# Splitting two weight units of the attention's output projection on GpSimd

## The chip, the cores and the metric

One core of a Trainium2 chip runs the whole kernel in one launch. The metric is the device time of one execution in microseconds (us), the median of three runs.

## The reference, cut to what matters

The model is a trunk of two layers over 256 tokens of width 1024. The change sits at the end of the second layer's attention, in its output projection:

```python
def nsa_attention(h, w_qg, w_o, k_cmp, v_cmp, k_slc, v_slc, k_win, v_win):
    ...
    o = lax.map(query_block, jnp.arange(t // Q_BLOCK))
    o = jnp.moveaxis(o, 0, 1).reshape(b, t, NSA_Q_W).astype(h.dtype)
    return o @ w_o          # [256, 1024] @ [1024, 1024], float32
```

## The kernel before

Every float32 product is made of three products of a rounded type, so each weight unit (128 partitions x 2048 numbers, 1 MB) is split first: `w_hi` is the rounded copy of `w_raw`, and `w_lo` is `w_raw` minus `w_hi`. In nearly all stages ScalarE (ACT) writes `w_hi` and VectorE (DVE) writes `w_lo`, each in one instruction per unit, while TensorE (PE) multiplies with the unit before. The projection, stage `wo`, has four units; units 0 and 1 are split during the attention loop, which goes over pairs of heads, p = 1 to 7. Because that loop already uses ACT (exponentials, copies of transposed probabilities) and DVE (maxima, scaling by 1/sum and gate), the two units are cut in quarters of 512 columns, one quarter in most iterations. PE runs its instructions in program order: scores of the next pair, transposes of this pair, output of the pair before; after the loop it waits for `lo_done` of unit 0 and goes on with the projection. A unit may be split once its data has landed and the unit that used the same slot has been multiplied (`unit_done`); the next load into a raw buffer waits for `lo_done`. GpSimd (POOL) makes constants and issues small transfers at the start, and issues a few more later.

Of the kernel before, what the change touches and what calls it, by code (L numbers as in the profile page):

```python
# [30 lines left out]
ALU = mybir.AluOpType  # L31
# [6 lines left out]
U0 = {}  # L38
# [30 lines left out]
def build(nc, x, p, mix_pre_norm, mix_post_norm, ffn_pre_norm, ffn_post_norm, gdn_w_in, gdn_conv_w, gdn_a_log,  # L69
          gdn_dt_bias, gdn_o_norm, gdn_w_out, kv_norm, kv_w, cmp_pos, cmp_w1, cmp_w2, nsa_w_qg, nsa_w_o,  # L70
          ffn_w_in, ffn_w_out, ple_w_in, ple_w_gate, out):
    with ExitStack() as ctx:
# [188 lines left out]
        def cargs(v):  # L261
            return (ACT.Copy,) if v == 0 else ()

        def odd(ap, b):
            return ap.rearrange("p h (m e b) -> p h m e b", e=2, b=b)[:, :, :, 1, :]

# [133 lines left out]
        @block.gpsimd  # L400
        def _(pool):
            g = nc.gpsimd
            def small_transfers():

                pool.wait_ge(landed[0], 16)
                pool.wait_ge(landed[1], 32)
                pool.wait_ge(ring[3], 32)
                pool.dma_start(wba[:, :, :], win[:, :, 6144:6176]).then_inc(S["small_in"], 16)
                pool.dma_start(wgt[:, :, :], wqg[:, :, 1024:1072]).then_inc(S["small_in"], 16)
                pool.dma_start(dtb[:, :], gdn_dt_bias[0].partition_broadcast(P)).then_inc(S["small_in"], 16)  # L410
                pool.dma_start(alog[:, :], gdn_a_log[0].partition_broadcast(P)).then_inc(S["small_in"], 16)
                for d in range(2):
                    pool.dma_start(w2k[:, :, d, :], cmp_w2[0].rearrange("(c p) n -> p c n", p=P)).then_inc(S["small_in"], 16)
                pool.dma_start(w2v[:, :, :], cmp_w2[1].rearrange("(c p) n -> p c n", p=P)).then_inc(S["small_in"], 16)
                for i in range(2):
                    pool.dma_start(ptok[:, i], p[i, 0].rearrange("(a p) d -> p a d", p=P)).then_inc(S["small_in"], 16)
                for n, row in ((0, mix_post_norm[0]), (1, ffn_post_norm[0])):
                    pool.dma_start(pgain[:, n, :], row.partition_broadcast(P)).then_inc(S["gain_in"], 16)

            n = [0]  # L420

            def sel(dst, src, op, fill, base, pattern, cm):

                if n[0]:
                    pool.wait_ge(S["cst_pool"], n[0])
                g.affine_select(out=dst, in_=src, compare_op=op, fill=fill, base=base, pattern=pattern,
                                channel_multiplier=cm).then_inc(S["cst_pool"], 1)
                n[0] += 1
            pool.wait_ge(S["cst_dve"], 2)
            sel(ident[:, :], ident[:, :], ALU.not_equal, 1.0, 0, [[-1, P]], 1)  # L430
            pool.wait_ge(S["cst_dve"], N_DCST)
            sel(tri_le[:, :], ones[:, :], ALU.is_ge, 0.0, 0, [[1, P]], -1)
            sel(tri_gt[:, :], ones[:, :], ALU.is_gt, 0.0, 0, [[-1, P]], 1)
            sel(identb[:, :], ident[:, :], ALU.is_ge, 0.0, 0, [[0, P]], 0)

            sel(causb[:, :], causb[:, :], ALU.is_ge, NEG, 0, [[-1, P]], 1)

            sel(cmask[:, :, :], cmask[:, :, :], ALU.is_ge, NEG, -31, [[P, TT], [-16, NC]], 1)

            for v in range(1, LV):  # L440
                b = 1 << v
                m = masks[:, v, :].rearrange("p (m b) -> p m b", b=b)
                sel(m, m, ALU.is_ge, 0.0, 0, [[-b, P // b], [0, b]], 1)
                sel(m, m, ALU.is_ge, 0.0, b - 1, [[b, P // b], [0, b]], -1)

            for base in (0, -P):
                sel(even0[:, :], even0[:, :], ALU.not_equal, 1.0, base, [[-1, P]], 2)

            sel(rmask[:, :], rmask[:, :], ALU.is_ge, 0.0, 0, [[-NC, NR]], 1)
            sel(rmask[:, :], rmask[:, :], ALU.is_ge, 0.0, NC - 1, [[NC, NR]], -1)  # L450
            assert n[0] == N_CST
            small_transfers()

            w1 = cmp_w1.rearrange("v (c p) n -> p v c n", p=P)
            for part in range(8):
                pool.wait_ge(S["unit_done"], U0["fin0"] + 2 * part + 2)
                pool.dma_start(pw1[:, part // 4, 4 * (part % 4):4 * (part % 4) + 4, :],
                               w1[:, part // 4, 4 * (part % 4):4 * (part % 4) + 4, :]).then_inc(S["w1_in"], 16)
            for n, row in ((0, mix_post_norm[1]), (1, ffn_post_norm[1])):
                pool.wait_ge(S["res_sb"], 4 * n + 4)  # L460
                pool.dma_start(pgain[:, n, :], row.partition_broadcast(P)).then_inc(S["gain_in"], 16)


        @block.tensor
# [608 lines left out]
        def _(act):  # L1073
# [439 lines left out]
                act.wait_ge(S["av_ps"], p + 1)  # L1513
                A(big[:, p, :], bank(p % 2, T), ACT.Copy).then_inc(S["ahi"], 1)

            def wo_quarter(m):
                u, part = divmod(m, 4)
                if part == 0:
                    act.wait_ge(landed[u], 16 * U0["wo"] + 16 + 16 * u - RING_OFF)
                    act.wait_ge(S["unit_done"], U0["wo"] + u - 1)  # L1520
                c4 = slice(part * 512, (part + 1) * 512)
                A(whi[:, place("wo", u), c4], raw[:, u, c4], ACT.Copy).then_inc(S["hi_done" if part == 3 else "wq_hi"], 1)

            exps(0)
            cmp_exp(0)
            turned(0, 0)
# [3 lines left out]
            for p in range(1, 8):  # L1530
                if p > 1:
                    out_hi(p - 1)
                turned(p, 0)
                for m in ((0,), (1,), (2,), (3,), (4,), (5,), (6, 7))[p - 1]:
                    wo_quarter(m)
                turned(p, 1)
                if p == 1:
                    out_hi(0)
                if p == 3:
                    cmp_copy(1, 7)  # L1540
                if p < 7:
                    exps(p + 1)
                if p == 1:
                    cmp_exp(1)
# [6 lines left out]
        def _(dve):  # L1551
# [3 lines left out]
            def split(stage, q, i=0):  # L1555

                u = i * 2 + (U0[stage] + q)
                n = unit_width(stage, i * 2 + q) if isinstance(i, int) else 4 * NW
                dve.wait_ge(S["hi_done"], u + 1)
                s, c0 = place(stage, q), DM * q if stage.startswith("pin") else 0  # L1560
                V.tensor_tensor(wlo[:, s, c0:c0 + n], ring_raw(u) if stage == "qkv" else raw[:, q, 0:n], whi[:, s, c0:c0 + n],  # L1561
                                ALU.subtract).then_inc(S["lo_done"], 1)

            def split_half(stage, q, part):

                if part:
                    dve.wait_ge(S["hi_done"], U0[stage] + q + 1)
                else:
                    dve.wait_ge(S["hi_half"], (0 if stage == "fin0" else 2) + q + 1)
                cols = slice(2 * NW * part, 2 * NW * (part + 1))  # L1570
                s = place(stage, q)
                last = V.tensor_tensor(wlo[:, s, cols], raw[:, q, cols], whi[:, s, cols], ALU.subtract)
                if part:
                    last.then_inc(S["lo_done"], 1)
# [541 lines left out]
                half = slice(64 * e, 64 * e + 64)  # L2116
                V.tensor_copy(kcz[half, :, e, :], ps[half, 6, 0:60].rearrange("p (g n) -> p g n", g=NG)).then_inc(S["kc_sb"], 1)
            V.tensor_copy(vrep[0:60], ps[0:60, 7, 0:256].rearrange("p (g d) -> p g d", g=NG)).then_inc(S["kc_sb"], 1)
            def wo_quarter(m):
                u, part = divmod(m, 4)  # L2120
                if part == 3:
                    dve.wait_ge(S["hi_done"], U0["wo"] + u + 1)
                else:
                    dve.wait_ge(S["wq_hi"], 3 * u + part + 1)
                c4 = slice(part * 512, (part + 1) * 512)
                s = place("wo", u)
                last = V.tensor_tensor(wlo[:, s, c4], raw[:, u, c4], whi[:, s, c4], ALU.subtract)
                if part == 3:
                    last.then_inc(S["lo_done"], 1)

            dve.wait_ge(S["kc_sb"], 3)
            for g in range(NG):
                V.tensor_tensor(vz[0:60, g], over(vrep[0:60, g], 1, NR), over(rmask[0:60, :], 2, ND),
# [13 lines left out]
            for p in range(1, 8):  # L2147
                weights(p, 0)
                if p < 7:
                    maxima(p + 1, 0, 0)  # L2150
                    maxima(p + 1, 1, 0)
                weights(p, 1)
                if p < 7:
                    maxima(p + 1, 0, 1)
                    maxima(p + 1, 1, 1)
                if p == 1:
                    cmp_shifted(1, 1)
                if p == 2:
                    cmp_weighted(1)
                out_lo(p - 1)  # L2160
                if p >= 3:
                    wo_quarter(p - 3)
            for m in (5, 6, 7):
                wo_quarter(m)
            out_lo(7)
            post(2, "wo", ((4, 5), (2, 3)), "fin1", 12, None, lambda a, ks: ffn_x_part(1, a, ks))
            ffn_and_ple(1)
    return nc
# [23 lines left out]
```

## Time and profile before

| | before |
|---|---|
| median of 3 runs | 970.57 us (970.51 to 972.28) |
| the profiled execution's own time | 970.94 us |
| span of the profile | 968.9 us |
| PE busy | 925.4 us, 96% |
| DVE busy | 583.3 us, 60% |
| ACT busy | 519.7 us, 54% |
| POOL busy | 23.3 us, 2% |
| 692 to 700 us, in the loop: PE / DVE / ACT busy | 6.31 / 6.68 / 6.91 us of 8 |

Busy time counts what an engine executes, not what it waits for. In the timeline rows below the columns are start in us, duration in us, engine, line, operation, output and inputs with their shapes, and in square brackets how long the engine sat idle before it and which instruction ended that. The chain of waits is the sequence of work that ended last, followed back from the last instruction; its rows have start, duration and the work.

### The profile page before, as it was taken

What the parts mean: (1) busy time and instruction counts of PE and PEld (TensorE: products, weight loads), DVE (VectorE), ACT (ScalarE), POOL (GpSimd) and SP (SyncE); (2) the same over time, 40 slices, a digit from 0 to 9 for tenths busy, and PEclk for the clock granted to TensorE, in tenths of its full rate; (3) what the DMA queues carried; (4) which work ended last, traced back from release to release, by engine and by line L of the source; (5) the groups of instructions that cost most, each with busy time, mean ns of one, the idle gap of its engine ahead of it and who ended that gap; (6) DMA issues with size and microseconds to landing.
All of it is one profiled execution on the core that took longest, in us unless ns stands there. A gap on an engine that the chain in (4) does not pass through costs nothing.

```text
span 968.9 us, 14299 instructions
## 1 busy us (share of the span) xinstructions
PE 925.4 (96%) x5437; PEld 781.1 (81%) x5437; DVE 583.3 (60%) x965; ACT 519.7 (54%) x919; POOL 23.3 (2%) x47
## 2 busy tenths in 40 slices
PE   5999989999999999999999999998889999999998
PEld 5989978797887877888887788997567788888776
DVE  5767775666566575555544666656857555554465
ACT  6554555766766446444443548245865644444352
POOL 5000000000000000000000000000000000000000
PEclk9999999999999999999999999999999999999999
DMA  9941202021112556777655654420024566565552
GB/s 320 330 138 44 88 0 88 10 78 44 45 45 90 193 166 212 236 232 240 192 175 171 208 186 154 150 88 2 1 89 141 169 191 193 174 191 176 171 187 100
DMA packets 105755, 138.30 MB, mean 143 GB/s; under 512 B 4569, under 2 KB 76514, under 8 KB 105698
## 3 DMA queue, kind: packets, MB, share of 16 engines
q1 hardware_dynamic: 103200, 130.04, 42.0%
q0 software_dynamic: 2160, 7.36, 2.1%
q8 instruction: 38, 0.62, 0.3%
q14 instruction: 19, 0.16, 0.1%
q10 hardware_dynamic: 338, 0.12, 0.0%
HBM read 136.45 MB, written 1.05 MB: 142 GB/s over the span
## 4 chain that ended last, share of the span: by engine, by line
PE 79%; ACT 10%; DVE 8%; issue 2%; ACTq 0%; DMA 0%; SPq 0%; DVEq 0%
PE ps L490 16%; PE ps L492 16%; PE ps L491 16%; PE ps L469 4%; PE ps L474 4%; PE ps L476 4%; PE ps L475 4%; DVE w_lo L1561 3%; ACT w_hi L1098 3%; PE ps L705 3%; PE ps L723 3%; PE ps L938 1%; PE ps L984 1%; ACT qkvT L1495 1%; PE ps L608 1%
## 5 line engine op out<-in xcount | busy, mean ns | idle before, releaser
L1561 DVE TENSOR_TENSOR w_lo<-w_raw,w_hi 128x2048 fp32r<-128x2048 f32 (+2 forms) x100 | 220.7, 2207 | 203.4 <-ACT w_hi L1098 203.3
L1098 ACT ACTIVATE w_hi<-w_raw 128x2048 fp32r<-128x2048 f32 (+2 forms) x100 | 184.4, 1844 | 191.0 <-PE ps L492 150.0
L490 PE MATMUL ps<-w_hi,x_hi 128*128 128x512 f32 x480 | 193.0, 402 | 7.4 <-DVE gdn L1772 2.2
L492 PE MATMUL ps<-w_hi,x_lo 128*128 128x512 f32 x480 | 187.7, 391 | 0.0
L491 PE MATMUL ps<-w_lo,x_hi 128*128 128x512 f32 x480 | 187.2, 390 | 0.0
L490 PEld LDWEIGHTS ps<-w_hi,x_hi 128*128 128x128 f32 x480 | 90.2, 188 | 29.7 <-issue 7.4
L492 PEld LDWEIGHTS ps<-w_hi,x_lo 128*128 128x128 f32 x480 | 90.1, 188 | 19.4
L491 PEld LDWEIGHTS ps<-w_lo,x_hi 128*128 128x128 f32 x480 | 90.3, 188 | 16.8
L474 PE MATMUL ps<-x_hi,w_hi 128*128 128x256 f32 x320 | 92.2, 288 | 0.3 <-DVE w_lo L1607 0.3
L475 PE MATMUL ps<-x_lo,w_hi 128*128 128x256 f32 x320 | 90.9, 284 | 0.0
L490 PE MATMUL ps<-w_hi,big 128*128 128x512 f32 x224 | 89.9, 401 | 1.0 <-DVE w_lo L1561 1.0
L476 PE MATMUL ps<-x_hi,w_lo 128*128 128x256 f32 x320 | 90.8, 284 | 0.0
L491 PE MATMUL ps<-w_lo,big 128*128 128x512 f32 x224 | 88.8, 396 | 0.0
L492 PE MATMUL ps<-w_hi,big 128*128 128x512 f32 x224 | 88.7, 396 | 0.0
L474 PEld LDWEIGHTS ps<-x_hi,w_hi 128*128 128x128 f32 x320 | 61.7, 193 | 3.5 <-issue 3.4
L475 PEld LDWEIGHTS ps<-x_lo,w_hi 128*128 128x128 f32 x320 | 61.7, 193 | 0.0
L476 PEld LDWEIGHTS ps<-x_hi,w_lo 128*128 128x128 f32 x320 | 61.7, 193 | 0.0
L1377 ACT ACTIVATE scr<-ps,rstd_col 128x256 f32<-128x256 f32 x44 | 20.6, 474 | 60.7 <-PE ps L492 60.7
L490 PEld LDWEIGHTS ps<-w_hi,big 128*128 128x128 f32 x224 | 42.2, 188 | 13.3 <-DVE w_lo L1561 3.2
L492 PEld LDWEIGHTS ps<-w_hi,big 128*128 128x128 f32 x224 | 42.2, 188 | 10.3
L491 PEld LDWEIGHTS ps<-w_lo,big 128*128 128x128 f32 x224 | 42.2, 188 | 9.7
L469 PE MATMUL ps<-ident,scr 128*128 128x128 f32 x200 | 35.2, 284 | 5.3 <-ACT scr L1181 5.3
(309 smaller groups left out, 1492.0 us busy)
## 6 DMA issues: line engine op xcount, KB each, us to landing
w_raw<-in_ffn_w_in SPq DMA_DIRECT2D x88, 512.0 KB, 4.5
w_raw<-in_ffn_w_out SPq DMA_DIRECT2D x40, 512.0 KB, 4.1
w_raw<-in_gdn_w_in SPq DMA_DIRECT2D x28, 512.0 KB, 4.8
gdn<-in_gdn_w_in SPq DMA_DIRECT2D x20, 512.0 KB, 8.8
w_raw<-in_gdn_w_out SPq DMA_DIRECT2D x16, 512.0 KB, 4.5
w_raw<-in_ple_w_gate SPq DMA_DIRECT2D x16, 512.0 KB, 4.5
w_raw<-in_kv_w SPq DMA_DIRECT2D x12, 512.0 KB, 4.4
qkvT<-in_cmp_w POOLq DMA_DIRECT2D x8, 512.0 KB, 5.3
```

The lines of the kernel that those rows point to most:

```text
L469: return nc.tensor.transpose(o, i, ident[:, :])
L474: mm(o, whi[:, q, col:col + P], xh(k), start=start, stop=False, skip_group_check=True)
L475: mm(o, whi[:, q, col:col + P], xl(k), start=False, stop=False, skip_group_check=True)
L476: return mm(o, wlo[:, q, col:col + P], xh(k), start=False, stop=stop, skip_group_check=True)
L490: mm(o, hi, w_h, start=first and kk == 0, stop=False, skip_group_check=True)
L491: mm(o, hi, w_l, start=False, stop=False, skip_group_check=True)
L492: return mm(o, lo, w_h, start=False, stop=end and kk == n - 1, skip_group_check=True)
L705: last = mm(bank((4, 0)[c], 2, P)[:, n, :], a_, r, start=True, stop=True)
L723: last = mm(bank(2 + c, 2, P)[:, n, :], TTp[:, c, n, :] if v else even0[:, :], yb[:, c, n, :], start=True, stop=True)
L1098: A(whi[:, place(stage, q), c0:c0 + n], ring_raw(u) if stage == "qkv" else raw[:, q, 0:n], ACT.Copy).then_inc(S["hi_done"], 1)
L1377: A(sil[:, par, a, :], bank(2 * par + a, 2, T)[:, 0, :], ACT.Silu, scale=rcol[:, a:a + 1]).then_inc(S["sg_done"], 1)
L1561: V.tensor_tensor(wlo[:, s, c0:c0 + n], ring_raw(u) if stage == "qkv" else raw[:, q, 0:n], whi[:, s, c0:c0 + n], ALU.subtract).then_inc(S[ ...
```

## The change

GpSimd now splits units 0 and 1 of `wo`, in quarters: a copy of 512 columns to `w_hi`, a wait for it, and a subtraction of 512 columns into `w_lo`. Its conditions are those of the old code (data landed, slot free), and it waits for the split of the last unit of stage `q` as well. ACT and DVE lose their quarters, and DVE waits for both units after the loop. Later waits on `hi_done` count two fewer.

```diff
+        def splits_on_pool(stage, i):
+            late = ("wo", "fin1", "fout1", "pin1", "gate1")
+            return 2 if stage in late and not (stage == "wo" and i == 0) else 0
...
+            for u in range(2):
+                s = place("wo", u)
+                pool.wait_ge(landed[u], 16 * U0["wo"] + 16 + 16 * u - RING_OFF)
+                pool.wait_ge(S["unit_done"], U0["wo"] + u - 1)
+                pool.wait_ge(S["lo_done"], U0["wo"] + u)
+                for part in range(4):
+                    c4 = slice(part * 512, (part + 1) * 512)
+                    g.tensor_copy(whi[:, s, c4], raw[:, u, c4]).then_inc(S["wq_hi"], 1)
+                    pool.wait_ge(S["wq_hi"], 4 * u + part + 1)
+                    last = g.tensor_tensor(wlo[:, s, c4], raw[:, u, c4], whi[:, s, c4], ALU.subtract)
+                last.then_inc(S["lo_done"], 1)
...
-            def wo_quarter(m):                                   # ScalarE
-                u, part = divmod(m, 4)
-                if part == 0:
-                    act.wait_ge(landed[u], 16 * U0["wo"] + 16 + 16 * u - RING_OFF)
-                    act.wait_ge(S["unit_done"], U0["wo"] + u - 1)
-                c4 = slice(part * 512, (part + 1) * 512)
-                A(whi[:, place("wo", u), c4], raw[:, u, c4], ACT.Copy).then_inc(S["hi_done" if part == 3 else "wq_hi"], 1)
...
                 turned(p, 0)
-                for m in ((0,), (1,), (2,), (3,), (4,), (5,), (6, 7))[p - 1]:
-                    wo_quarter(m)
                 turned(p, 1)
...
-                dve.wait_ge(S["hi_done"], u + 1)
+                dve.wait_ge(S["hi_done"], u + 1 - splits_on_pool(stage, i))
...
-            def wo_quarter(m):                                   # VectorE
-                u, part = divmod(m, 4)
-                ...
-                last = V.tensor_tensor(wlo[:, s, c4], raw[:, u, c4], whi[:, s, c4], ALU.subtract)
-                if part == 3:
-                    last.then_inc(S["lo_done"], 1)
...
                 out_lo(p - 1)
-                if p >= 3:
-                    wo_quarter(p - 3)
-            for m in (5, 6, 7):
-                wo_quarter(m)
             out_lo(7)
+            dve.wait_ge(S["lo_done"], U0["wo"] + 2)
```

## Rows read from the trace of the kernel before

**Rows 1.** Timeline of one loop iteration, all engines: quarters and what follows each.

```profile
701.74 0.63 ACT L1522 ACTIVATE w_hi<-w_raw 128x512 fp32r<-128x512 f32 x1
...
703.06 0.87 ACT L1509 ACTIVATE qkvT<-ps 128x384 f32<-128x384 f32 x2 [0.70 <-PE ps L469]
...
704.06 0.68 DVE L2127 TENSOR_TENSOR w_lo<-w_raw,w_hi 128x512 fp32r<-128x512 f32 x1
...
705.58 0.18 DVE L2090 RECIPROCAL head_stats<-head_stats 128x4 f32<-128x4 f32 x1 [0.84 <-ACT qkvT L1500]
```

**Rows 2.** Chain of waits just after the first weights, 655 to 670 us.

```profile
659.42 0.28 DVE qkvT L2098
659.74 1.01 PE ps L469 x6
```

**Rows 3.** Groups by line of POOL: busy us, mean ns of one.

```profile
L426 POOL TENSOR_SCALAR_AFFINE_SELECT level_masks<-level_masks 128x128 f32<-128x128 f32 x12 | 5.6, 467 | 0.8
...
L426 POOL TENSOR_SCALAR_AFFINE_SELECT row_masks<-row_masks 128x4 f32<-128x4 f32 x2 | 0.4, 197 | 0.1
```

More of the change, by code:

```diff
@@ L1566, in split_half @@
                 if part:
-                    dve.wait_ge(S["hi_done"], U0[stage] + q + 1)
+                    dve.wait_ge(S["hi_done"], U0[stage] + q + 1 - splits_on_pool(stage, 0))
                 else:
@@ L2118, in _ @@
             V.tensor_copy(vrep[0:60], ps[0:60, 7, 0:256].rearrange("p (g d) -> p g d", g=NG)).then_inc(S["kc_sb"], 1)
-            def wo_quarter(m):
-                u, part = divmod(m, 4)
-                if part == 3:
[L2122 to L2126, printed above, removed]
-                last = V.tensor_tensor(wlo[:, s, c4], raw[:, u, c4], whi[:, s, c4], ALU.subtract)
-                if part == 3:
-                    last.then_inc(S["lo_done"], 1)
             dve.wait_ge(S["kc_sb"], 3)
```

## The prediction

> Where the change acts, the attention loop is a ring from ACT's exponentials through DVE's scaling to PE's scores and transposes and back to ACT's copies. The change takes eight quarters of about 0.63 us from ACT and eight of 0.68 us from DVE, 10 us of work. Hardly any of it lies on the path: after ACT's quarter ACT still sits idle for 0.70 us until PE's transposes end, and after DVE's quarter DVE sits idle for 0.84 us until the next exponentials end [rows 1]. The last iteration has two quarters on ACT and three on DVE behind it, but PE then has unit 0 of the projection to multiply. So the work removed returns 0 to 0.5 us.
>
> The work added is 16 POOL instructions of 512 columns. From 467 ns for 128 columns and 197 ns for 4, one is about 1.3 us at most and, at half that slope, 0.8 us; 12 to 21 us in all [rows 3]. That is ready long before the projection, so its length costs nothing by itself. But it falls at the loop's start, about 654 to 680 us, where DVE's scaling is on the chain of waits with PE's transposes right behind it [rows 2]. My main case is that such DVE instructions wait out a POOL instruction on a shared path to SBUF. Some four to eight of the 16 would each delay the chain by 0.5 to 1 us: 2 to 8 us, likeliest 4.5 us, of which next to nothing is given back.
>
> That mechanism is the rule of the Trainium skill, "SBUF — State Buffer", section "Who interferes with whom": GpSimd and a VectorE instruction that uses both port pairs exclude each other for a whole instruction. No row of before shows it, since POOL is idle there.
>
> The strongest way to the other side is that POOL and DVE hardly meet, and that the emptier ACT and DVE shorten each iteration a little: 969.5 us.
>
> I predict 975.0 us, with a range of 970.2 to 981.0. Chances: faster by over 0.2%: 0.11; within 0.2%: 0.24; slower by over 0.2%: 0.65.

## The result, and the profile after

| | before | after |
|---|---|---|
| median | 970.77 us (970.33 to 972.28, 6 runs) | 981.34 us (979.14 to 983.76, 6 runs) |
| ratio, 95% interval | | 1.0104 (1.0092 to 1.0115) |
| the profiled execution's own time | 970.94 us | 979.14 us |
| span of the profile, mean granted clock | 968.9 us, 1.00 | 977.4 us, 0.996 |
| PE / DVE / ACT / POOL busy | 925.4 / 583.3 / 519.7 / 23.3 us | 927.7 / 586.2 / 515.2 / 38.3 us |

The kernel became 10.6 us slower by the medians. The profile after is of the fastest of its six executions, which lost 8.2 us against the profiled execution before. GpSimd's work is in the profile as planned; this is its timeline after (start, duration, engine, line, operation, shapes), the first two instructions of each unit:

```profile
653.92 0.61 POOL L474 CAST w_hi<-w_raw 128x512 fp32r<-128x512 f32 x1 [104.10 <-PE ps L492]
654.61 1.26 POOL L476 TENSOR_TENSOR w_lo<-w_raw,w_hi 128x512 fp32r<-128x512 f32 x1
...
670.88 0.61 POOL L474 CAST w_hi<-w_raw 128x512 fp32r<-128x512 f32 x1 [9.13 <-PE ps L492]
671.57 1.26 POOL L476 TENSOR_TENSOR w_lo<-w_raw,w_hi 128x512 fp32r<-128x512 f32 x1
```

A quarter takes 0.61 us for the copy and 1.26 us for the subtraction; the 16 instructions take 15.4 us and are over at 678.8 us, some 45 us before TensorE needs unit 0. So their length delays nothing. What they do to VectorE is seen in its groups by line (busy us, mean ns of one | idle before), from 655 to 680 us, after:

```profile
L2103 DVE TENSOR_SCALAR qkvT<-qkvT,head_stats 128x128 f32<-128x128 f32 x8 | 7.0, 878 | 0.1
...
L2054 DVE TENSOR_REDUCE head_stats<-ps 128x2 f32<-128x512 f32 x4 | 2.6, 678 | 0.0
L2098 DVE SCALAR_TENSOR_TENSOR head_stats<-head_stats,gates 128x4 f32<-128x4 f32 x4 | 2.0, 504 | 0.1
...
L2014 DVE TENSOR_TENSOR scr<-ps,gdn 128x512 f32<-128x512 f32 x2 | 1.4, 687 | 3.5 <-PE ps L492 3.5
L2096 DVE RECIPROCAL head_stats<-head_stats 128x4 f32<-128x4 f32 x4 | 0.7, 167 | 0.0
```

and in the same view before, for the same stretch of work, 655 to 671 us:

```profile
L2097 DVE TENSOR_SCALAR qkvT<-qkvT,head_stats 128x128 f32<-128x128 f32 x8 | 2.3, 284 | 0.1
L2048 DVE TENSOR_REDUCE head_stats<-ps 128x2 f32<-128x512 f32 x3 | 2.0, 685 | 0.0
...
L2092 DVE SCALAR_TENSOR_TENSOR head_stats<-head_stats,gates 128x4 f32<-128x4 f32 x4 | 0.7, 163 | 0.1
```

The scaling of 128 columns went from 284 to 878 ns and the tiny operation on 4 columns with two inputs from 163 to 504 ns. The reductions and products that read PSUM kept their times (685 and 678 ns, 688 before and 687 now), and so did the reciprocal of 4 columns. Those means hold instructions that GpSimd never met; single rows show the same. While the GpSimd subtraction below ran, two reductions took 0.74 us (0.75 before) and a reciprocal 0.16 us (0.17 before), but the operation on 4 columns with two inputs that met another one took 1.18 us:

```profile
671.67 1.18 DVE L2098 SCALAR_TENSOR_TENSOR head_stats<-head_stats,gates 128x4 f32<-128x4 f32 x1
...
675.47 0.74 DVE L2054 TENSOR_REDUCE head_stats<-ps 128x2 f32<-128x256 f32 x2
675.48 1.26 POOL L476 TENSOR_TENSOR w_lo<-w_raw,w_hi 128x512 fp32r<-128x512 f32 x1
676.13 0.16 DVE L2096 RECIPROCAL head_stats<-head_stats 128x4 f32<-128x4 f32 x1
```

The chain of waits after, at the place of [rows 2] (start, duration, work), is now made of those stretched instructions:

```profile
656.62 1.44 DVE gdn L2072
...
658.56 1.37 DVE qkvT L2103
659.93 0.62 DVE qkvT L2104
660.55 1.28 DVE qkvT L2103
661.83 0.28 DVE qkvT L2104
662.15 2.45 PE ps L485 x9
```

The last row shows the second loss. Nine transposes took 2.45 us, where before six took 1.01 us [rows 2]. TensorE's timeline after shows how long it sat idle before its transposes:

```profile
660.60 0.55 PE L485 MATMUL ps<-ident,qkvT 128*128 128x128 f32 x3 [3.17 <-DVE qkvT L2104]
662.15 2.45 PE L485 MATMUL ps<-ident,qkvT 128*128 128x128 f32 x9 [1.00 <-DVE qkvT L2104]
...
673.78 0.55 PE L485 MATMUL ps<-ident,qkvT 128*128 128x128 f32 x3 [1.73 <-DVE qkvT L2104]
675.60 0.90 PE L485 MATMUL ps<-ident,qkvT 128*128 128x128 f32 x3 [1.27 <-DVE qkvT L2104]
```

The table by stretch says why the nine were slow. Its columns are the stretch, its length, the busy time of TensorE, its weight loads, VectorE, ScalarE and GpSimd (with the number of instructions), the granted clock as a share of the full one, the DMA engines' share and GB/s:

```profile
660.00:662.00 2.00, 0.55 (x3) 0.31 (x3) 2.00 (x3) 0.49 (x1) 1.67 (x2) 0.99 0.00 0
662.00:664.00 2.00, 1.85 (x8) 1.31 (x9) 1.93 (x9) 0.54 (x2) 0.00 (x0) 0.50 0.51 137
664.00:666.00 2.00, 2.00 (x13) 2.00 (x12) 2.00 (x6) 1.81 (x7) 0.00 (x0) 0.65 0.96 348
...
676.00:678.00 2.00, 2.00 (x11) 1.41 (x11) 1.93 (x6) 0.49 (x1) 1.92 (x3) 0.50 0.00 0
678.00:680.00 2.00, 2.00 (x18) 1.32 (x15) 2.00 (x4) 0.49 (x2) 0.76 (x1) 0.74 0.07 17
```

After each of two stalls TensorE was granted the lower of its two levels, 1.2 instead of 2.4 GHz, for some 3 us in this execution. The Trainium skill, "TensorE: Matmul & The Clock Gate", section "What's actually happening", names these two levels as the only ones; 0.50 and 1.00 in the rows agree.

Measured from the start of VectorE's addition of the compressed mask (655.87 us before, 655.53 after) to the first scores of pair 3 (677.70 and 686.18 us), the stretch grew from 21.83 to 30.65 us, by 8.82 us. From there on the two traces run alike: one turn of the loop takes 6.83 us before and 6.82 us after, and the next weight split of the projection starts 8.44 us later (725.49 and 733.93 us), which is also the difference of the spans to 0.1 us. In this execution the loss lies in 30 us, and nothing is given back. The other five, 980.75 to 983.76 us, had lower mean clocks (0.994 to 0.990), and the lower the clock, the longer they took.

### The profile page after: what moved, and what is told of

The parts are those of the page before. It is cut to its first block, busy times and chain, and to the rows that moved or that the text cites. A ratio compares the mean times of both kernels' runs of the same rounds, so it can differ in the third digit from the quotient of the medians.

```text
span 977.4 us, 14300 instructions
## 1 busy us (share of the span) xinstructions
PE 927.7 (95%) x5437; PEld 782.1 (80%) x5437; DVE 586.2 (60%) x957; ACT 515.2 (53%) x911; POOL 38.3 (4%) x63
## 4 chain that ended last, share of the span: by engine, by line
PE 79%; ACT 9%; DVE 8%; issue 2%; DMA 1%; ACTq 0%; SPq 0%; DVEq 0%
PE ps L506 16%; PE ps L508 16%; PE ps L507 16%; PE ps L485 4%; PE ps L490 4%; PE ps L492 4%; PE ps L491 4%; DVE w_lo L1567 4%; ACT w_hi L1114 3%; PE ps L721 3%; PE ps L739 3%; PE ps L954 1%; PE ps L1000 1%; ACT qkvT L1511 1%; PE ps L624 1%
```

## The experiments

Theory A: VectorE instructions that use SBUF in certain ways wait for GpSimd's, and TensorE, left idle, loses its clock. Theory B: the loss comes from what was taken off ScalarE and VectorE, with the new order of waits. Theory C: GpSimd's load itself lowers the clock.

### GpSimd's work added to the kernel before

ScalarE and VectorE keep their quarters; GpSimd copies and subtracts 512 columns eight times, at about the same times as in the changed kernel, into a tile that is no longer used.

```diff
+                for part in range(4):
+                    ...
+                    src = masks[:, 0:4, :].rearrange("p a b -> p (a b)")
+                    g.tensor_copy(spare[:, 0:512], src).then_inc(S["extra"], 1)
+                    pool.wait_ge(S["extra"], 8 * u + 2 * part + 1)
+                    g.tensor_tensor(spare[:, 640:1152], src, spare[:, 0:512], ALU.subtract).then_inc(S["extra"], 1)
```

> The kernel before, whole, with ACT and DVE keeping their eight quarters each; GpSimd only gets the same 16 instructions of 512 columns at the same places in addition, on tiles that nothing else reads at that time, so nothing depends on their results. Theory A (DVE instructions that use SBUF a second way wait for GpSimd's, and TensorE, left idle, loses its clock): the whole loss appears though no wait and no work of ACT or DVE was changed: 979 to 984 us, DVE instructions of 1.2 to 1.4 us where before had 0.3, granted clock below 1 after the stall. Theory B (the loss comes from what was taken off ACT and DVE, the new order of waits and transfers): 970.3 to 971.5 us, as before. Theory C (GpSimd's use of SBUF slows no DVE instruction but its load lowers the clock): clock below 1, DVE durations as before.

Measured: 984.97 us against 971.77 us, ratio 1.0134 (1.0117 to 1.0151), a little over the expected range. VectorE's timeline in that kernel, at its second stall:

```profile
674.31 1.18 DVE L2104 SCALAR_TENSOR_TENSOR head_stats<-head_stats,gates 128x4 f32<-128x4 f32 x1
675.53 0.70 DVE L2109 TENSOR_SCALAR qkvT<-qkvT,head_stats 128x128 f32<-128x128 f32 x1
...
676.41 1.28 DVE L2109 TENSOR_SCALAR qkvT<-qkvT,head_stats 128x128 f32<-128x128 f32 x1
```

The whole loss, and 2.6 us more, appears with no work taken off anybody. Theory B falls as the main cause. The clock fell for longer here: worked out from the tables by stretch, TensorE was at 1.2 GHz for some 20 us of the profiled execution (mean clock 0.988), against some 7 us in the changed kernel's (0.996). Why it stayed down longer was not isolated, so a part of GpSimd's load in that is not ruled out.

### The changed kernel with GpSimd's quarters moved

Two quarters now wait for the transposes of pair 0, and the other six for the scores of pairs 2 to 7, one each.

```diff
+                    m = 4 * u + part
+                    if m < 2:
+                        pool.wait_ge(S["ptr_ps"], 4)
+                    else:
+                        pool.wait_ge(S["sc_ps"], 4 * m + 4)
                     c4 = slice(part * 512, (part + 1) * 512)
                     g.tensor_copy(whi[:, s, c4], raw[:, u, c4]).then_inc(S["wq_hi"], 1)
```

> The changed kernel, where each GpSimd quarter waits for one more event of the attention loop, so that the same 16 instructions fall where VectorE is in maxima from PSUM or idle: two quarters after the transposes of pair 0, and one after the scores of each of the pairs 2 to 7. Theory A: the waits vanish, and with them the idle time of TensorE and the clock's fall: 970.0 to 971.5 us at clock 1.0, although ACT and DVE still do not split and all waits of the change stand. Theory B: 979 to 984 us. Theory C (GpSimd's load itself lowers the clock): clock still below 1 and 973 us or more.

Measured: 971.90 us against 971.77 us, ratio 1.0003 (0.9994 to 1.0013). Absolute times of both kernels lie 1 us higher here than in the table of the result, with a mean clock of 0.998 in all executions of this kernel and in most of the kernel before's; the stretch from mask to scores is 21.83 us (656.60 to 678.43 us), as before to the hundredth. GpSimd is seen in the idle places, and one turn of the loop is still 6.83 us (678.43 to 685.26 us):

```profile
696.50 0.61 POOL L479 CAST w_hi<-w_raw 128x512 fp32r<-128x512 f32 x1 [6.07 <-PE ps L1009]
697.19 1.27 POOL L481 TENSOR_TENSOR w_lo<-w_raw,w_hi 128x512 fp32r<-128x512 f32 x1
```

The two quarters after pair 0 still made VectorE wait, but where it had 2.54 us to spare before (1.30 us of it is left, by its next idle time):

```profile
663.68 0.55 DVE L2085 TENSOR_SCALAR cmp_stats<-cmp_stats 128x16 f32<-128x16 f32 x1
...
664.55 1.05 DVE L2089 TENSOR_TENSOR cmp_stats<-cmp_stats,gates 128x16 f32<-128x16 f32 x1
```

So the same 16 instructions cost nothing at other times, within the interval of -0.6 to +1.3 us, and the 10 us of work taken off ScalarE and VectorE are worth nothing either.

### The kernel before with VectorE held up and GpSimd idle

```diff
             cmp_shifted(0, 6)
+            hold(SPIN[0], 0)      # 7 reductions of 384 columns, results unused
             weights(0, 0)
...
             q_out(3)
+            hold(SPIN[1], 20)     # 6 more
```

> The kernel before with GpSimd idle; VectorE gets 7 reductions of 384 columns before the weights of pair 0 and 6 before the weights of pair 1, about 3.7 and 3.2 us of plain delay at the two places where the changed kernel's chain waited, results unused. Theory A with the clock lost through TensorE's idle time: 6.5 to 7.2 us of direct delay plus a half-clock stretch after each stall, 979 to 984 us, granted clock below 1, runs that differ by some us as in the changed kernel. Theory C (GpSimd's load lowers the clock): only the direct delay, 977 to 978 us, clock 1.0.

Measured: 979.97 us against 971.77 us, ratio 1.0086 (1.0069 to 1.0102). The holds delayed VectorE by 3.23 us (657.84 to 661.07 us) and 2.76 us (671.88 to 674.64 us), 5.99 us in all and less than I had expected; the kernel lost 8.20 us. The table by stretch of this kernel, with POOL at 0:

```profile
659.00:661.00 2.00, 0.00 (x0) 0.00 (x0) 2.00 (x5) 0.00 (x0) 0.00 (x0) 1.00 0.00 0
661.00:663.00 2.00, 0.93 (x5) 0.78 (x6) 1.86 (x11) 0.30 (x1) 0.00 (x0) 0.86 0.00 0
663.00:665.00 2.00, 2.00 (x11) 1.46 (x10) 2.00 (x8) 1.18 (x3) 0.00 (x0) 0.50 0.00 0
```

A stall of TensorE is enough to lower the clock, with GpSimd silent. The rest of the loss, 8.20 - 5.99 = 2.2 us, is put down to the clock. It is rough, since the interval of the ratio stands for a loss of 6.7 to 9.9 us; in the profiled execution the stretch from mask to scores grew by 8.53 us (656.31 to 686.67 us), 2.5 us more than the holds. Theory C isn't needed for the fall of the clock.

### The changed kernel with TensorE kept busy in the stalls

```diff
             scores(1, 1)
+            keep_busy(24)     # matmuls of 256 columns into bank 7, results unused
             turned(0, 0)
...
+                if p == 1:
+                    pe.wait_ge(S["pts_act"], 4)
+                    keep_busy(20)
                 turned(p, 0)
```

> The changed kernel with GpSimd as it is; TensorE gets 24 matmuls of 256 columns into an unused bank before the transposes of pair 0 and 20 before those of pair 1, where it would sit idle for VectorE, results unused. Theory A with the clock lost through idle time: the VectorE waits stay at 6.7 us and the clock stays at 1.0, so 977 to 978 us, and the runs lie close together. Theory C (GpSimd's load lowers the clock): clock below 1 and 980 to 984 us.

Measured: 979.89 us (977.67 to 980.82) against 971.77 us, ratio 1.0078 (1.0061 to 1.0095). The median missed the expected 977 to 978 us: the second half-clock stretch was gone, but the first was not, in the profiled execution (980.82 us):

```profile
663.33 0.55 PE L485 MATMUL ps<-ident,qkvT 128*128 128x128 f32 x3 [1.00 <-DVE qkvT L2113]
664.21 1.36 PE L485 MATMUL ps<-ident,qkvT 128*128 128x128 f32 x6 [0.33 <-DVE qkvT L2113]
```

and its table by stretch:

```profile
665.00:667.00 2.00, 2.00 (x11) 2.00 (x10) 2.00 (x6) 1.68 (x7) 0.00 (x0) 0.50 0.99 362
```

After the fillers little idle time was left, 1.00 us and 0.33 us between the transposes, and the clock fell all the same. One execution of the four, at a mean clock of 1.000, took 977.67 us. That left open whether GpSimd's load had a part in it, and the next run fills those gaps too.

### The same with the gaps between the halves filled

The first filler has 26 matmuls instead of 24, and there are two more:

```diff
                     last.then_inc(S["ptr_ps"], 1)
+                    if p < 2 and e == 0 and b == 0:
+                        keep_busy(8 if p == 0 else 5)
```

> As the run before it with TensorE's fillers (24 and 20 matmuls), with 26 instead of 24 and with 8 and 5 more in the gaps between the two halves of the first transposes, where TensorE still sat idle for 1.00 and 0.68 us and after the first of which the clock still fell. GpSimd's work is unchanged. Clock lost through idle time: no half-clock stretch is left, 977 to 978.5 us, which leaves 6 to 7 us for the VectorE waits alone. GpSimd's load lowers the clock: the half-clock stretch after 664 us stays, 979.5 us or more.

Measured: 979.51 us (979.01 to 979.88, 5 runs) against 971.20 us, ratio 1.0086 (1.0072 to 1.0099). That is 1 us above the expected range and just where the other theory had it, so the time alone decides nothing. But the clock around the change came out as expected: in the profiled execution no stretch of 2 us from 653 to 695 us is below 1.00, for example

```profile
663.00:665.00 2.00, 1.61 (x12) 1.03 (x11) 1.93 (x9) 0.59 (x2) 0.05 (x1) 1.00 0.41 77
665.00:667.00 2.00, 2.00 (x19) 2.00 (x18) 2.00 (x5) 1.94 (x8) 0.00 (x0) 1.00 0.94 339
...
677.00:679.00 2.00, 1.36 (x13) 0.70 (x9) 1.97 (x4) 0.39 (x2) 1.92 (x3) 1.00 0.00 0
```

with GpSimd as busy as in the changed kernel (1.92 of 2 us in the last row). So here it is the stalls that lower the clock, not GpSimd's load. A part of the extra time comes from elsewhere: the mean clock was 0.998 in all five executions, and in the profiled one the granted clock was 0.50 from 124 to 126 us, more than 500 us before GpSimd's quarters, and TensorE's work at 300 us was 0.66 us behind that of the kernel before. The profiles of the kernel with the moved quarters and of the one with VectorE held up and GpSimd idle have the same fall at the same place, and those of the kernels before and after don't. So it does not come from the change.

The stretch from mask to scores is 29.73 us here (656.75 to 686.48 us), 7.90 us over before, at full clock: this is the price of VectorE's waits alone. In the changed kernel's profile the same stretch grew by 8.82 us, so there the clock added only 0.9 us. The 7.90 us are more than the 6.7 us expected, and than the 6.3 us (3.6 and 2.7 us) by which the first two places of the changed kernel were delayed, because a third wait comes to light, which there was hidden behind TensorE at half clock:

```profile
678.09 0.55 PE L485 MATMUL ps<-ident,qkvT 128*128 128x128 f32 x3 [0.28 <-DVE qkvT L2115]
679.56 0.55 PE L485 MATMUL ps<-ident,qkvT 128*128 128x128 f32 x3 [0.92 <-DVE qkvT L2115]
```

## Why the prediction was wrong in size and right in direction

- **The work taken off ScalarE and VectorE returns 0 to 0.5 us: held, at 0.** With the same GpSimd work held back to later, harmless times the kernel took 971.90 us against 971.77 us (ratio 1.0003, 0.9994 to 1.0013), and one turn of the attention loop takes 6.83 us with or without the quarters.
- **GpSimd's 16 instructions take 12 to 21 us, and that length costs nothing: held.** They took 15.4 us and ended some 45 us before TensorE used the result. The single copy, 0.61 us, lay below the estimate of 0.8 to 1.3 us and the subtraction, 1.26 us, near its top, so the sum came out right in part by luck.
- **VectorE instructions wait out a GpSimd instruction on the way to SBUF, on the chain of waits: held, and this is the main cause.** The first scaling of 128 columns took 1.37 us where before had 0.29 us, and an operation on 4 columns 1.18 us instead of 0.17 us. The kernel before, with the same 16 GpSimd instructions only added and their results unused, took 984.97 us against 971.77 us. This agrees with the Trainium skill, "SBUF — State Buffer", section "Who interferes with whom": a VectorE instruction in a two-port mode, or with two inputs in SBUF, and a GpSimd instruction that reads SBUF exclude each other for the whole instruction, and a reduction doesn't take part. In the trace two reductions that ran during a GpSimd subtraction took 0.74 us (0.75 us before), and a product with one input in PSUM that met a GpSimd copy took 0.69 us, as before. With the GpSimd instructions moved to times when VectorE reads PSUM or has time to spare, the loss was gone (971.90 against 971.77 us).
- **Four to eight waits of 0.5 to 1 us, 2 to 8 us and likeliest 4.5 us together: the main step that failed, in its size.** Twelve VectorE instructions waited, 0.08 to 1.08 us each, six of them 1.0 us or more. VectorE's scaling of pair 0 was over 3.6 us later (7.89 us after the start of the compressed mask in place of 4.27), that of pair 1's first head took 2.7 us longer (4.08 in place of 1.41) and that of its second 1.6 us (2.98 in place of 1.40): 7.9 us. With TensorE filled up so that its clock stayed at full speed, the stretch of work around them was 7.90 us longer, so then all of it is on the chain. It had been taken that some of the GpSimd instructions would fall between VectorE's needs; but GpSimd started its next instruction within 0.1 us of the last, and so VectorE's run of scalings, each ready at once, met one after another.
- **A term was put at nothing without a reason: TensorE's clock.** While VectorE waited, TensorE sat idle for 3.17 and 1.00 us, later for 1.73 and 1.27 us, and both times was granted 1.2 instead of 2.4 GHz, for some 3 us in the profiled execution. That the stalls did it is shown from two sides. With matmuls put into TensorE's stalls (results unused) and GpSimd as busy as in the changed kernel, no stretch around the change was below full clock, and the kernel took 979.51 us against 971.20 us. With GpSimd idle and VectorE simply held up, the clock fell too, and 5.99 us of delay cost 8.20 us. How much the clock cost the changed kernel is only roughly known. In the profiled execution, the fastest of six, the stretch grew by 8.82 us where the waits alone make it 7.90: 0.9 us. For the median 10.6 - 7.9 = 2.7 us are left. The six executions get longer as their mean clock gets lower, from 979.14 us at 0.996 to 983.76 us at 0.990, which fits, but only the fastest was profiled.
- **The sum: 970.6 + 4.5 gave 975.0 us.** With what was measured it is 970.8 + 7.9 us, 978.7 us, and the rest up to 981.34 us is what is put down to the clock. So the waits alone, near the upper end of their 2 to 8 us, would have stayed below the 981.0 us that the forecast allowed. The strongest way to the other side, 969.5 us through shorter turns of the loop, did not occur: the turns kept their length (6.83 us before, 6.82 us after).

The main cause of the 10.6 us, outright: GpSimd's copies and subtractions ran just where VectorE's scaling alone held up TensorE, and stretched VectorE instructions of 0.2 to 0.4 us to as much as 1.4 us, 7.9 us in all; the clock that TensorE lost in the stalls is the likely rest.

## What to carry to other kernels

An idle engine is not free labour: ask which instructions of the others take the same way into SBUF, and whether one of those is on the chain of waits at that moment. Here the same GpSimd work cost 10.6 us when it started as early as its data allowed, and nothing when each piece waited for a point at which VectorE reduces from PSUM or has time to spare; long slack before the deadline is no reason to start early. And a stall of TensorE of a few us is to be priced with the clock it may lose afterwards: here some 1 to 3 us on top of 6 to 8 us of delay.

## What the runs showed of the hardware that had not been expected

- The loser was nearly always VectorE. In the changed kernel its instructions were stretched by up to 1.08 us, while GpSimd's copies took 0.79 us instead of 0.61 at worst and its subtractions 1.39 us instead of 1.26. The two engines fell into turns: one GpSimd instruction, a scaling or two, the next GpSimd instruction.
- A tiny instruction waits as long as a large one: 4 columns with two inputs in SBUF took 1.18 us instead of 0.17, while a reciprocal of 4 columns, with one input, took 0.16 us in the midst of a GpSimd subtraction.
- With extra matmuls put into the changed kernel only before the first transposes of pairs 0 and 1, TensorE's clock still fell after idle gaps of 1.00 and 0.33 us among short transposes. It did not fall after gaps of 0.63 and 0.32 us at the same place of the kernel before, nor after 0.28 and 0.92 us, a little later, in the kernel with extra matmuls between the transposes too. So the gaps alone don't tell when it falls, and these runs don't show what else decides it.
- Nor did the clock stay down equally long: in all some 7 us in the profiled execution of the changed kernel, and some 20 us in that of the kernel before with GpSimd's work added, after stalls of TensorE of similar length (1.79, 0.92 and 1.61 us, then 1.85 and 0.87 us).
